# The rope's partner rows: from two matrix products on TensorE to an exchange of partitions on VectorE

**Trace summary.** How to read it: one execution, slowest core, us unless ns; L and a number is a source line. 1 busy time by engine, 2 the same in 40 slices (tenths; PEclk the granted TensorE clock), 3 DMA queues, 4 the chain that set the end, 5 groups by cost and what they waited for, 6 DMA issues and landing times.

```text
span 3537.3 us, 44571 instructions
## 1 busy us (share of the span) xinstructions
PE 3508.2 (99%) x16020; PEld 2812.3 (80%) x16020; DVE 1948.2 (55%) x2486; ACT 1382.0 (39%) x1951; POOL 467.1 (13%) x321
## 2 busy tenths in 40 slices
PE   9999999999999999999999999999999999999998
PEld 6777888888777788888888876788878887678886
DVE  7888544425888654433544487633273327873324
ACT  4555433323555443323332266423142224653223
POOL 3333010001333110001200211200020003030002
PEclk9999999999999999999999999999999999999999
DMA  3111322223221222223222211222222222122222
GB/s 123 60 60 66 107 96 97 99 95 114 69 69 60 92 99 95 95 97 111 95 95 95 95 65 61 89 95 100 96 84 98 98 95 84 54 72 101 95 96 100
DMA packets 88530, 315.42 MB, mean 89 GB/s; under 512 B 10080, under 2 KB 10720, under 8 KB 88160
## 3 DMA queue, kind: packets, MB, share of 16 engines
q1 hardware_dynamic: 85968, 305.75, 25.2%
q10 hardware_dynamic: 2448, 8.13, 0.7%
HBM read 309.64 MB, written 4.19 MB: 89 GB/s over the span
## 4 chain that ended last, share of the span: by engine, by line
PE 89%; DVE 7%; DVEq 2%; ACT 1%; issue 1%; DMA 0%; ACTq 0%; SPq 0%
PE ps L1841 22%; PE ps L1843 21%; PE ps L1842 21%; PE sc L1841 5%; PE sc L1842 5%; PE sc L1843 5%; DVE w_lo L1120 2%; DVE h_lo L1595 1%; PE ps L2027 1%; DVEq L1453 1%; PE sc L2099 1%; PE sc L2306 1%; DVEq L1619 1%; PE ps L2329 1%; PE ps L1942 1%
## 5 line engine op out<-in xcount | busy, mean ns | idle before, releaser
L1120 DVE TENSOR_TENSOR w_lo<-raw,w_hi 128x1024 fp32r<-128x1024 f32 x573 | 737.6, 1287 | 1116.3 <-ACT w_hi L544 1115.8
L544 ACT ACTIVATE w_hi<-raw 128x1024 fp32r<-128x1024 f32 x573 | 606.8, 1059 | 1443.3 <-PE ps L1843 787.7
L1841 PE MATMUL ps<-h_hi,w_hi 128*128 128x512 f32 x2576 | 1049.5, 407 | 8.6 <-DVE h_lo L1130 6.5
L1843 PE MATMUL ps<-h_hi,w_lo 128*128 128x512 f32 x2576 | 1005.6, 390 | 0.0
L1842 PE MATMUL ps<-h_lo,w_hi 128*128 128x512 f32 x2576 | 1005.1, 390 | 0.0
L1841 PEld LDWEIGHTS ps<-h_hi,w_hi 128*128 128x128 f32 x2576 | 484.4, 188 | 143.3 <-issue 43.6
L1843 PEld LDWEIGHTS ps<-h_hi,w_lo 128*128 128x128 f32 x2576 | 483.9, 188 | 103.2
L1842 PEld LDWEIGHTS ps<-h_lo,w_hi 128*128 128x128 f32 x2576 | 485.2, 188 | 96.7 <-issue 8.9
L1841 PE MATMUL ps<-hid_hi,w_hi 128*128 (+1 forms) x792 | 309.7, 391 | 0.0
L1843 PE MATMUL ps<-hid_hi,w_lo 128*128 (+1 forms) x792 | 308.2, 389 | 0.0
L1842 PE MATMUL ps<-hid_lo,w_hi 128*128 (+1 forms) x792 | 308.2, 389 | 0.0
(11 more groups left out here) (322 smaller groups left out, 4356.1 us busy)
## 6 DMA issues: line engine op xcount, KB each, us to landing
raw<-wts SPq DMA_DIRECT2D x573, 512.0 KB, 3.2
x<-xT ACTq DMA_DIRECT2D x1, 2048.0 KB, 8.6
parked<-x ACTq DMA_DIRECT2D x8, 256.0 KB, 2.0
x<-parked ACTq DMA_DIRECT2D x1, 2048.0 KB, 7.9
outT<-x SPq DMA_DIRECT2D x8, 256.0 KB, 2.1
x<-xT SPq DMA_DIRECT2D x5, 256.0 KB, 7.0
x<-xT ACTq DMA_DIRECT2D x3, 256.0 KB, 5.6
raw<-wts SPq DMA_DIRECT2D x2, 256.0 KB, 4.8
```

What stands on the lines that cost most here:

```text
L544: act(w_hi[:, s].rearrange("p a b -> p (a b)"), raw[:, s, :], ACT.Copy).then_inc(s_whi, 1)
L1120: tt(w_lo[:, s].rearrange("p a b -> p (a b)"), raw[:, s, :], w_hi[:, s].rearrange("p a b -> p (a b)").bitcast(F32), ALU.subtract).then_inc ...
L1841: mm(out, w_hi[:, s, b, :], hi, start=start, stop=False, skip_group_check=True)
L1843: return mm(out, w_lo[:, s, b, :], hi, start=False, stop=stop, skip_group_check=True)
```

**Old kernel.**

| what | value |
|---|---|
| time, median of 3 runs | 3539.91 us (3539.76 to 3540.23) |
| the profiled execution's own time | 3539.06 us |
| its span in the trace | 3537.3 us |
| granted clock of TensorE, mean | 0.998 |
| busy over the span: TensorE, VectorE, ScalarE, GpSimd | 3508.2 (99%), 1948.2 (55%), 1382.0 (39%), 467.1 us (13%) |
| busy from 108 to 230 us: TensorE, VectorE | 121.69, 101.92 us |
| busy from 40 to 66 us: TensorE, VectorE | 26.00, 21.97 us |
| all that TensorE waited for others from 50 to 1260 us | 2.2 us in 7 waits, 1.9 of it for `w_lo` of VectorE |
| VectorE's waits for the products of `swap` | 16.5 us in 6 waits |

**Reference program.**

```python
def apply_partial_rope(t, cos, sin):
    c = cos[:, :, None, None, :].astype(t.dtype)
    s = sin[:, :, None, None, :].astype(t.dtype)
    half = ROT_DIM // 2                       # 8
    t1 = t[..., :half]
    t2 = t[..., half:ROT_DIM]
    rot = jnp.concatenate([t1 * c - t2 * s, t2 * c + t1 * s], axis=-1)
    return jnp.concatenate([rot, t[..., ROT_DIM:]], axis=-1)

def diff_attention(h_q, h_k, h_v, cos, sin, lam, norm_gain, layer):
    ...
    q = h_q.reshape(B, S, DA_HEADS, 2, DA_QK_DIM)
    k = h_k.reshape(B, S, DA_HEADS, 2, DA_QK_DIM)
    ...
    q = apply_partial_rope(q, cos, sin) * (DA_QK_DIM ** -0.5)
    k = apply_partial_rope(k, cos, sin)
```

**Modification.**

`rotate` takes the partner rows itself: a `stream_shuffle` on VectorE, once for the queries' tile and once for the keys', reads the tile in `M` and writes `rt` with the partitions exchanged within every group of 32 after the list `PARTNER` (0 to 7 with 8 to 15, the rest in place). Its output lies in SBUF, and the product with the sines then reads and writes `rt`. The signs of the swap matrix go into the sines: the frequency of the first 8 rows is negative, so that their sine is. `swap`, its semaphore, its matrix and the matrix's load are gone.

```diff
+PARTNER = [m + 8 if m < 8 else m - 8 if m < 16 else m for m in range(32)]
...
-        swap1 = place("swap1", [P, P])
...
-            eng.dma_start(swap1[:], a_c1[:, 256:384]).then_inc(s_ident, 16)
...
                 def rotate(h):
                     hh = L * HEADS + h
-                    eng.wait_ge(s_sw, hh + 1)
+                    for i, tile in enumerate((T_Q, T_K)):
+                        eng.stream_shuffle(rt[i][:], row(M, tile + h), PARTNER)
+                    eng.drain()
                     for i in range(2):
-                        tt(rt[i][:], ps[(2, 5)[i]][:], sin1[:], ALU.mult)
+                        tt(rt[i][:], rt[i][:], sin1[:], ALU.mult)
                     eng.drain()
                     eng.wait_ge(s_rc, hh + 1)
                     for i, dst in enumerate((qr, kr)):
...
-                def swap(h):
-                    hh = L * HEADS + h
-                    eng.wait_ge(s_bank, projected(L, h, T_K))
-                    if hh:
-                        eng.wait_ge(s_wT, hh * 4)
-                        eng.wait_ge(g_S, hh * 2)
-                    mm(ps[2][:], swap1[:], row(M, T_Q + h), start=True, stop=True)
-                    mm(ps[5][:], swap1[:], row(M, T_K + h), start=True, stop=True).then_inc(s_sw, 1)
...
-                    if n == 5:
-                        swap(0)
...
-                    if h < HEADS - 1:
-                        swap(h + 1)
                     fill(18)
...
-    invf = np.where(d < 16, inv[d % half], 0.0).astype(np.float32)
+    invf = np.where(d < half, -inv[d % half], np.where(d < 2 * half, inv[d % half], 0.0)).astype(np.float32)
```

More of the change, by code:

```diff
@@ L318, in build @@
         s_eps = sem("small_consts_loaded")
-        s_ident = sem("swap_and_identity_loaded")
+        s_ident = sem("identity_loaded")
         s_warm = sem("warm_tile_cleared")
@@ L365, in build @@
         s_rc = sem("rope_cosine_part_ready")
-        s_sw = sem("rope_partner_ready")
         s_qk = sem("rotated_ready")
@@ L512, in _ @@
                 eng.dma_start(x[:, k, :], a_x[:, k, :]).then_inc(s_x[k], 16)
-            eng.dma_start(epsc[:], a_c1[:, 384:389]).then_inc(s_eps, 16)
+            eng.dma_start(epsc[:], a_c1[:, 256:261]).then_inc(s_eps, 16)
             eng.dma_start(ones[:], a_c1[:, 128:256]).then_inc(s_ones, 16)
             eng.dma_start(sq[0][:].bitcast(I32), a_pos.partition_broadcast(P)).then_inc(s_pos, 16)
-            eng.dma_start(swap1[:], a_c1[:, 256:384]).then_inc(s_ident, 16)
             eng.dma_start(ident[:], a_c1[:, 0:128]).then_inc(s_ident, 16)
@@ L520, in _ @@
                 eng.dma_start(raw[:, s, :], a_wts[2 + s]).then_inc(s_raw[s], 16)
-            eng.dma_start(scanm[:], a_c1[:, 389:901]).then_inc(s_const, 16)
+            eng.dma_start(scanm[:], a_c1[:, 261:773]).then_inc(s_const, 16)
             eng.dma_start(mask_in[:, 0:len(LEVELS) * P], a_m1).then_inc(s_const, 16)
@@ L1355, in _ @@
                 if L == 0:
-                    eng.wait_ge(s_ident, 32)
+                    eng.wait_ge(s_ident, 16)
                     eng.wait_ge(s_const, 48)
@@ L2423, in constants @@
     scan[:, ::P] = 0.0
-    c1 = np.concatenate([ident, ones, swap, cols, scan], 1)
+    c1 = np.concatenate([ident, ones, cols, scan], 1)
     m1 = np.zeros((P, len(LEVELS), P), np.float32)
```

**Forecast.** TensorE was taken to bound the first block. Six head boundaries at 1.74 us give 10.4 us, the layer starts 0: 3539.9 - 10.4 = 3529.5 us; predicted 3529.6 us, 8 times in 10 between 3526.8 and 3532.6.

**Effect.** The edit hardly moved the run time (-0.27%).

The changed kernel takes 3530.01 us (median of 10 runs, 3529.0 to 3531.34); the kernel before took 3539.94 us in the runs beside it (10 runs, 3539.22 to 3540.68). The ratio is 0.9973, with a 95% interval from 0.9965 to 0.9981: faster by 9.9 us, 0.27%.

The account below looks back on a forecast made before the run.

Parts of the forecast that it names:

- A pair of products holds TensorE for 1.74 us: At the six head boundaries, each product with the swap matrix occupies TensorE 0.87 us, about 1.74 us for the pair.
- Six pairs count, the two at the layer starts do not: Six head boundaries give back 6 x 1.74 = 10.4 us; both layer starts together are taken as 0.
- Two shuffles cost about 1.3 us and fit where VectorE waited: VectorE at head boundaries: two shuffles estimated at 1.29 us, from 214.5; weight part ready about 220.3, wanted at 222.2.
- The shuffles lose 0 to 1 us at the layer starts: Both layer starts together: taken as 0, with up to 1 us of loss.
- 2 us of slack: At the layer starts: some 2 us of slack against the 1.3 us by which the two shuffles delay VectorE.
- the 10.4 forecast: At the six head boundaries: removing the pairs of products gives back 6 x 1.74 = 10.4 us.

**Why the prediction was right.**

The forecast was 3529.6 us, a gain of 10.3 us; measured were 3530.0 us and 9.9 us.

The main cause: the change takes 1.74 to 1.79 us out of TensorE's queue at each of the six head boundaries, where TensorE waits for nobody, neither before nor after, and these six give 10.6 us. With all products kept, unread, and VectorE shuffling, the kernel took 3540.4 us: the gain was gone, although VectorE's wait for the products, 2.8 us at each boundary, was gone too. With the products kept at the six boundaries alone it took 3540.1 us, with products at the two layer starts alone 3529.8 us, as without any.

Point by point:

- *A pair of products holds TensorE for 1.74 us.* Read from the starts of two neighbours, 0.87 us apart. The steps between equal marks in neighbouring heads of the two traces were 1.74 to 1.79 us. Right.
- *Six pairs count, the two at the layer starts do not.* At a layer's start VectorE is late with the next chunk's weight part in any case. After the change TensorE waits 1.57 and 1.43 us for it, where before the pair filled the time; and the stretch over the second layer's start took 557.40 us with the pair and 557.38 without. Multiplying 1.74 by all eight pairs would have given 13.9 us, 4 too many. Right.
- *Two shuffles cost about 1.3 us and fit where VectorE waited.* They are 0.62 us apart and take 1.44 us with the drain, against 1.29 assumed. The next weight part was ready 1.9 us before its use, as forecast (220.3 against 222.2 us). Slightly undersized, without effect at the boundaries.
- *The shuffles lose 0 to 1 us at the layer starts.* The sum took 0; in the traces it was 0.65 us in the first head of the first layer and 0.08 us in the second layer's. This term was mis-sized, inside the loss that had been allowed for. It rested on 2 us of slack, for which no row was given. In the trace of the kernel before, 2 us is the slack of the weight part that VectorE makes just ahead of the rope step (ready at 57.15, used at 59.23), and the shuffles do not delay that one; the weight part behind them had 6 us (62.00 to 68.06). The path that ended later was another: VectorE's operand `X` for the first products of the gated recurrence. Its slack was 1.00 us, it came 1.46 us later counted from the first scores, and TensorE started on it 0.51 us later.

The sum from the traces is 10.61 at the boundaries, 0.22 before the first scores and 0.02 between the layers, less 0.65 and 0.08: 10.1 us, the difference of the spans. The 0.22 is not shown to come from the change, as the traces of the six kernels came to the first scores anywhere from 64.54 to 66.19 us. So the closeness of the total owes something to luck: the boundaries gave 0.2 us more than the 10.4 forecast, and with those 0.22 us they made up for more than half of the 0.73 us lost in the first heads.

The slack has an end. With the shuffles done three times, 3.0 us more of VectorE for each head, the kernel took 3547.7 us, slower than before the change. What was expected was 3541 us, with a wait of 1 us at each boundary and a loss of 2 to 3 us in each first head. The waits at the boundaries were 0.93 to 0.95 us in five cases and 1.56 in one, but these heads grew by 1.26 to 1.89 us; the first heads lost 4.55 and 3.02 us. In the first of them TensorE stood idle for 3.33 us and then had a granted clock of 0.64 from 74.5 to 79.3 us; the work from there to the next scores took 1.56 us longer than in the changed kernel.

**What to carry to other kernels.**

Where one engine is busy throughout, price a removal by that engine's time, place by place: read the queue ahead of the instruction that follows, and strike the places where that instruction would have had to wait for something else. A wait of another engine that vanishes is no gain by itself, but it is where replacement work fits. Before adding to that engine, look for every operand it makes in the next stretch, not only for the one that comes first: the slack that broke here belonged to a later one, and the slack that had been counted on belonged to one made before the added work.

**What the runs showed of the hardware.**

A shuffle within groups of 32 partitions costs VectorE about what a product of two tiles costs: 0.73 us busy against 0.69 for 128 x 512 fp32, and starts 0.62 us apart. Every shuffle comes with a load of its selection, even with an unchanged list, in 0.01 to 0.02 us.

An idle TensorE of 3.33 us was followed by a granted clock of 0.64 over 4.8 us; after 2.84 us in the other layer the clock stayed at 1.00.
